# The next conv tile's first block ahead of each output projection, and the second norm's channel sum on VectorE

## The diff under test

On TensorE block 0 of tile ti + 1 is computed ahead of the output projection of tile ti, so that the loop reads: block 0, output of the tile before, blocks 1 to 7. The sum of squares of the next tile moves from behind block 7 to ahead of block 3 (ahead of block 6 in the first tile). For all tiles but the last, seven additions on VectorE (`dve_A_sum`) add up the eight chunks of squares, and one ones-matmul ahead of block 4 takes the place of eight ahead of block 3. The squares are taken in two halves, so the additions can begin while the output projection runs. `A_h` becomes two buffers, and `A_y` gets a second slot for its chunk 0. The order of work on ScalarE and VectorE is laid out anew to fit: the eight additions of the output (`add`) now stand behind block 0 of the next tile, the norm of the next tile moves from the output projection into blocks 3 to 7, the second norm into blocks 4 to 7 and into block 0 and the output projection one tile later. Addresses of other buffers shift. The core of the diff:

```diff
-        A_h = at(149984, "A_h", [128, KC, AW], BF16)
-        A_y = at(157312, "A_y", [128, KC, AW], BF16)
...
+        A_h = [at(149248, "A_h0", [128, KC, AW], BF16), at(221920, "A_h1", [128, KC, AW], BF16)]
+        A_y = at(156576, "A_y", [128, KC + 1, AW - 2], BF16)
...
+        def a_hi(i):
+            return 0 if i == NA - 1 else (i + 1) % 2
+
         def a_hn(i):
-            return packed(A_h, a_sz[i])
+            return packed(A_h[a_hi(i)], a_sz[i])
+
+        def wait_h_out(e, i):
+            e.wait_ge(a_ho[a_hi(i)], 16 * sum(a_hi(j) == a_hi(i) for j in range(i + 1)))
+
+        def a_y(ti, c):
+            return A_y[:, KC if c == 0 and ti % 2 else c, 0:a_sz[ti]]
...
-            e.wait_ge(a_sq2, i + 1)
-            e.wait_ge(a_ln, min(i + 2, NA))
-            if i == NA - 1:
+            e.wait_ge(a_sq2, 2 * i + 1)
+            e.wait_ge(a_ln, min(i + 3, NA))
+            if i >= NA - 2:
                 e.wait_ge(a_ln2, i)
+            if i < NA - 1:
+                e.wait_ge(a_ch, 7 * (i + 1))
+                e.matmul(bank[7][:, 0:a_sz[i]], lhsT=ones[:, :], rhs=a_hn(i)[:, 0, :], start=True, stop=True).then_inc(a_st2, 1)
+                return
...
-                if i >= 2:
-                    e.wait_ge(a_ln2, i - 1)
+                if i >= 3:
+                    e.wait_ge(a_ln2, i - 2)
...
-            stats(0)
-            for ti in range(NA):
-                T = a_sz[ti]
-                W = T + 2
-                for q in range(24):
-                    if ti and q == 9:
+            def project(ti, k):
+                W = a_sz[ti] + 2
+                if ti == 0 and k in (0, 1, 2, 4, 6):
+                    e.wait_ge(a_wci[(0, 1, 2, 2, 3, 3, 4, 4)[k]], 16)
+                for j in range(3):
+                    if ti and (k, j) == (4, 0):
                         pe_A_stats2(e, ti - 1)
-                    u = 24 * ti + q
-                    k, j = q // 3, q % 3
-                    if ti == 0 and j == 0 and k in (0, 1, 2, 4, 6):
-                        e.wait_ge(a_wci[(0, 1, 2, 2, 3, 3, 4, 4)[k]], 16)
+                    if ti + 1 < NA and (k, j) == ((3, 0) if ti else (6, 0)):
+                        stats(ti + 1)
+                    u = 24 * ti + 3 * k + j
                     if u >= 5:
                         proj_bank_free(u - 5)
                     for c in range(KC):
-                        if q == 0:
+                        if k == 0 and j == 0:
                             e.wait_ge(a_xn, 8 * ti + c + 1)
                         mm = e.matmul(bank[u % 5][:, 0:W], lhsT=A_wci[:, k, c, j * 128:(j + 1) * 128], rhs=A_xn[ti % 2][:, c, 0:W],
                                       start=(c == 0), stop=(c == KC - 1))
                     mm.then_inc(a_pj, 1)
-                if ti + 1 < NA:
-                    stats(ti + 1)
+
+            def output(ti):
+                T = a_sz[ti]
                 if ti == 0:
                     e.wait_ge(a_wco, 16)
                 for oc in range(KC):
...
                     for c in range(KC):
                         if oc == 0:
                             e.wait_ge(a_yd, 8 * ti + c + 1)
-                        mm = e.matmul(bank[5 + v % 2][:, 0:T], lhsT=A_wco[:, c, oc * 128:(oc + 1) * 128], rhs=A_y[:, c, 0:T],
+                        mm = e.matmul(bank[5 + v % 2][:, 0:T], lhsT=A_wco[:, c, oc * 128:(oc + 1) * 128], rhs=a_y(ti, c),
                                       start=(c == 0), stop=(c == KC - 1))
                     mm.then_inc(a_op, 1)
+
+            stats(0)
+            for ti in range(NA):
+                project(ti, 0)
+                if ti:
+                    output(ti - 1)
+                for k in range(1, KC):
+                    project(ti, k)
+            output(NA - 1)
...
-        def act_A_sq2(e, i):
-            e.wait_ge(a_rd, 8 * i + 8)
-            if i:
-                e.wait_ge(a_ho, 16 * i)
-            e.activation(out=a_hn(i), in_=A_x[i % 3][:, :, 1:a_sz[i] + 1], func=AF.Square).then_inc(a_sq2, 1)
+        def act_A_sq2(e, i, h):
+            if h != 1 and i >= 2:
+                wait_h_out(e, i - 1 if i == NA - 1 else i - 2)
+            e.wait_ge(a_rd, 8 * i + (4 if h == 0 else 8))
+            lo, hi = ((0, 4), (4, 8), (0, 8))[h]
+            e.activation(out=a_hn(i)[:, lo:hi, :], in_=A_x[i % 3][:, lo:hi, 1:a_sz[i] + 1], func=AF.Square).then_inc(a_sq2, 1)
...
                 for k in range(KC):
                     copy_c(k)
+                    if ti and k == 1:
+                        act_A_sq2(e, ti - 1, 1)
+                    if ti and k == 3 and ti + 1 < NA:
+                        fin(ti + 1)
                     tap(k)
+                    if ti and k == 3:
+                        act_A_fin2(e, ti - 1)
                     if ti == 2:
                         if k == 0:
                             e.wait_ge(c_bias, 16)
                         e.activation(out=A_eb[:, 3 * k:3 * k + 3, :], in_=A_bias[:, 3 * k:3 * k + 3, :], func=AF.Exp).then_inc(c_eb, 1)
                     if ti and k == 0:
-                        act_A_sq2(e, ti - 1)
-                    if ti and k == 2:
-                        act_A_fin2(e, ti - 1)
-                    if k == 3 and ti + 1 < NA:
-                        sq(ti + 1)
-                if ti + 1 < NA:
-                    fin(ti + 1)
+                        act_A_sq2(e, ti - 1, 0)
+                        if ti + 1 < NA:
+                            sq(ti + 1)
+                        store(ti - 1)
+                    if ti == 0 and k == 3:
+                        sq(1)
+                    if ti == 0 and k == 5:
+                        fin(1)
+            wait_h_out(e, NA - 3)
             store(NA - 1)
...
+        def dve_A_sum(e, i, k):
+
+            h = a_hn(i)
+            T = a_sz[i]
+            e.wait_ge(a_sq2, 2 * i + (1 if k < 3 else 2))
+            if k:
+                e.wait_ge(a_ch, 7 * i + k)
+            e.tensor_tensor(out=h[:, 0, :] if k == 6 else A_rstd2[:, 0:T], in0=h[:, 0, :] if k == 0 else A_rstd2[:, 0:T],
+                            in1=h[:, k + 1, :], op=ALU.add).then_inc(a_ch, 1)
...
+            def add(i, oc):
+                T = a_sz[i]
+                x = A_x[i % 3][:, oc, 1:T + 1]
+                e.wait_ge(a_op, 8 * i + oc + 1)
+                e.tensor_tensor(out=x, in0=bank[5 + (8 * i + oc) % 2][:, 0:T], in1=x, op=ALU.add).then_inc(a_rd, 1)
...
-                for k in range(KC):
-                    gate(k)
-
-                    if ti and 3 <= k < 7:
-                        dve_A_norm2(e, ti - 1, (2 * k - 6,))
-                    conv(k)
-                    if ti and 3 <= k < 7:
-                        dve_A_norm2(e, ti - 1, (2 * k - 5,))
-                for oc in range(KC):
-                    if ti + 1 < NA:
-                        apply(ti + 1, oc)
-                    e.wait_ge(a_op, 8 * ti + oc + 1)
-                    e.tensor_tensor(out=xw[:, oc, 1:T + 1], in0=bank[5 + (8 * ti + oc) % 2][:, 0:T], in1=xw[:, oc, 1:T + 1],
-                                    op=ALU.add).then_inc(a_rd, 1)
+                    e.tensor_tensor(out=a_y(ti, k), in0=bank[(3 * n + 2) % 5][:, 1:T + 1], in1=t[:, 0:T], op=ALU.mult).then_inc(a_yd, 1)
+                second = ti >= 2
+                nxt = ti + 1 < NA
+                gate(0)
+                if second:
+                    dve_A_norm2(e, ti - 2, (5,))
+                conv(0)
+                if ti:
+                    for oc in range(KC):
+                        add(ti - 1, oc)
+                        if second and oc < 2:
+                            dve_A_norm2(e, ti - 2, (6 + oc,))
+                        if oc >= 5:
+                            dve_A_sum(e, ti - 1, oc - 5)
+                if ti == 4:
+
+                    e.wait_ge(c_ebo, 16)
+                    e.memset(FB[0]["xn"][:, :, 0:1], 0.0).then_inc(FB[0]["s_halo"], 1)
+                if ti == 5:
+                    e.wait_ge(a_end, 1)
+                    e.tensor_copy(out=FB[0]["xn"][:, :, m_sz[0] + 1:m_sz[0] + 2], in_=A_ends[:, :, 0:1]).then_inc(FB[0]["s_halo"], 1)
+                gate(1)
+                conv(1)
+                if ti == 0:
+                    for k in range(2, 6):
+                        gate(k)
+                        conv(k)
+                    apply(1, 0)
+                    apply(1, 1)
+                    gate(6)
+                    apply(1, 2)
+                    conv(6)
+                    apply(1, 3)
+                    apply(1, 4)
+                    gate(7)
+                    for c in (5, 6, 7):
+                        apply(1, c)
+                    conv(7)
+                    continue
+                dve_A_sum(e, ti - 1, 3)
+                dve_A_sum(e, ti - 1, 4)
+                gate(2)
+                dve_A_sum(e, ti - 1, 5)
+                conv(2)
+                dve_A_sum(e, ti - 1, 6)
+                gate(3)
+                if nxt:
+                    apply(ti + 1, 0)
+                conv(3)
+                if nxt:
```

(78 more changed lines are left out.)

## The program it belongs to

```python
def rmsnorm(x, w):
    xf = x.astype(jnp.float32)
    y = xf * lax.rsqrt(jnp.mean(xf * xf, axis=-1, keepdims=True) + EPS)
    return (y * w.astype(jnp.float32)).astype(x.dtype)

def short_conv_mixer(xn, w_in, conv_w, w_out):
    b_g, c_g, h = jnp.split(xn @ w_in, 3, axis=-1)
    return (b_g * dwconv3(c_g * h, conv_w)) @ w_out      # dwconv3: centred, 3 taps, per channel

# layer 0
h = rmsnorm(x, norm_w[0, 0])
x = x + short_conv_mixer(h, conv_in[0], conv_w[0], conv_out[0])
h = rmsnorm(x, norm_w[0, 1])                             # the second norm
x = x + conv_ffn(h, ffn_up[0], ffn_conv_w[0], ffn_conv_b[0], ffn_down[0])
```

## Where the time went without the edit

| what | before |
|---|---|
| median of 3 runs | 3120.8 us (3119.14 to 3146.54) |
| the profiled execution's own time | 3120.02 us |
| its span, slowest of 8 cores | 3118.2 us (cores 3114.3 to 3118.2) |
| PE busy | 3055.5 us, 98% |
| DVE busy | 1877.4 us, 60% |
| ACT busy | 1187.4 us, 38% |
| POOL busy | 529.0 us, 17% |
| chain that ended last | PE 94%, DVE 2%, ACT 1%, issue 1%, DMA 1% |

### One profiled run, no edit

How to read it: one execution, slowest core, us unless ns; L and a number is a source line. 1 busy time by engine, 2 the same in 40 slices (tenths; PEclk the granted TensorE clock), 3 DMA queues, 4 the chain that set the end, 5 groups by cost and what they waited for, 6 DMA issues and landing times.

```text
span 3118.2 us, 54435 instructions; the slowest of 8 cores (3114.3 to 3118.2 us)
## 1 busy us (share of the span) xinstructions
PE 3055.5 (98%) x18808; PEld 1689.6 (54%) x18808; DVE 1877.4 (60%) x2902; ACT 1187.4 (38%) x1824; POOL 529.0 (17%) x726
## 2 busy tenths in 40 slices
PE   6999999999999999999999999998999999999998
PEld 2454444555455545555777777664555545554556
DVE  3666666662486258614466665667775587548744
ACT  2343333440344044402455454556442354224421
POOL 0000000000000000002666666673000000000000
PEclk9999999999999999999999999999999999999999
DMA  9343131554256435543101010141635566444523
GB/s 195 112 115 115 61 133 50 104 128 100 51 129 173 89 56 135 150 110 113 22 17 30 15 31 14 23 116 35 130 76 132 117 98 154 132 109 88 149 71 73
DMA packets 68168, 292.32 MB, mean 94 GB/s; under 512 B 10304, under 2 KB 43968, under 8 KB 48704
## 3 DMA queue, kind: packets, MB, share of 16 engines
q0 software_dynamic: 16224, 124.26, 22.6%
q1 hardware_dynamic: 49968, 147.35, 14.8%
q10 hardware_dynamic: 1712, 17.23, 1.4%
HBM read 329.93 MB, written 81.58 MB: 132 GB/s over the span
## 4 chain that ended last, share of the span: by engine, by line
PE 94%; DVE 2%; ACT 1%; issue 1%; DMA 1%; POOL 0%; another core or an unknown queue 0%; DVEq 0%; ACTq 0%; SPq 0%; POOLq 0%
PE bank L922 19%; PE bank L930 19%; PE bank L952 16%; PE bank L836 11%; PE bank L1131 10%; PE bank L1138 5%; PE bank L850 4%; PE bank L1007 3%; PE bank L1163 2%; PE bank L1189 2%; PE bank L1078 1%; DMA vecs_sb<-vecs 1%; PE bank L812 0%; PE bank L797 0%; DVE C_hn L1707 0%
## 5 line engine op out<-in xcount | busy, mean ns | idle before, releaser
L922 PE MATMUL bank<-F_xn,F_w 128*128 128x458 bf16 (+2 forms) x3168 | 677.2, 357 | 5.5 <-DVE F_t L1749 3.7
L930 PE MATMUL bank<-F_xn,F_w 128*128 128x456 bf16 (+2 forms) x3168 | 676.1, 357 | 0.0
L952 PE MATMUL bank<-F_a,F_wd 128*128 128x456 bf16 (+2 forms) x2640 | 512.3, 355 | 0.0
L922 PEld LDWEIGHTS bank<-F_xn,F_w 128*128 128x128 bf16 x3168 | 309.1, 98 | 311.1 <-issue 14.2
L930 PEld LDWEIGHTS bank<-F_xn,F_w 128*128 128x128 bf16 x3168 | 310.0, 98 | 301.4
L1396 ACT ACTIVATE F_t<-F_t 128x456 f32<-128x456 f32 x378 | 220.2, 582 | 597.3 <-DVE F_t L1749 597.1
L952 PEld LDWEIGHTS bank<-F_a,F_wd 128*128 128x128 bf16 x2640 | 257.2, 97 | 250.3
L1788 DVE TENSOR_TENSOR F_a<-bank,F_t 128x456 bf16<-128x456 f32 x378 | 238.7, 631 | 224.4 <-ACT F_t L1396 222.0
L1131 PE MATMUL bank<-C_hn,C_w 128*128 128x512 bf16 x1536 | 360.7, 379 | 2.3 <-DVE C_kt L1932 2.3
L836 PE MATMUL bank<-A_xn,A_wci 128*128 128x458 bf16 (+2 forms) x1728 | 343.6, 358 | 3.5 <-DVE A_xn L1637 3.0
L445 POOL DMA_DIRECT2D F_w<-ffn_up x66 | 35.0, 531 | 1633.9 <-PE bank L930 1440.5
(11 more groups left out here) (143 smaller groups left out, 2615.6 us busy)
## 6 DMA issues: line engine op xcount, KB each, us to landing
F_w<-ffn_up POOLq DMA_DIRECT2D x66, 1024.0 KB, 9.2
F_wd<-ffn_down POOLq DMA_DIRECT2D x24, 1408.0 KB, 11.8
F_x<-x_d SPq DMA_DIRECT2D x15, 1832.0 KB, 8.0
x_d<-A_x ACTq DMA_DIRECT2D x9, 1832.0 KB, 5.8
x_d<-F_x SPq DMA_DIRECT2D x9, 1832.0 KB, 9.6
A_x<-x_tiles SPq DMA_DIRECT2D x8, 1832.0 KB, 11.3
x_d<-D_xs SPq DMA_DIRECT2D x6, 1832.0 KB, 6.7
C_w<-attn_qkv POOLq DMA_DIRECT2D x12, 768.0 KB, 7.8
```

The costliest lines, as they stand in the source:

```text
L922: mm = e.matmul(bank[cu % 2][:, 0:n + 2], lhsT=w[:, c, q * 128:(q + 1) * 128], rhs=b["xn"][:, c, m0:m0 + n + 2], start=(c == 0), stop=(c = ...
L930: mm = e.matmul(bank[UB[cu % 3]][:, 0:n], lhsT=w[:, c, (2 + q) * 128:(3 + q) * 128], rhs=b["xn"][:, c, 1 + m0:1 + m0 + n], start=(c == 0), ...
L952: mm = e.matmul(bank[DB[u % 3]][:, 0:n], lhsT=b["wd"][wn % 2][:, c, q * 128:(q + 1) * 128], rhs=b["a"][:, c, m0:m0 + n], start=(c == 0), s ...
```

## Timing with the edit

Faster: a run takes 0.63% less time than it did.

| | before | after |
|---|---|---|
| median of 20 runs | 3146.61 us (3119.14 to 3562.23) | 3127.12 us (3117.83 to 3685.8) |
| ratio to before, 95% interval | | 0.9937 (0.9923 to 0.9952) |
| profiled execution's own time | 3120.02 us | 3126.39 us |
| its span, slowest of 8 cores | 3118.2 us (3114.3 to 3118.2) | 3124.8 us (3105.8 to 3124.8) |
| PE busy | 3055.5 us, 18808 matmuls | 3046.0 us, 18752 matmuls |

The ratio has to be read with the kernel before in view. In this measurement 16 of its 20 runs took 3144.9 to 3148.4 us and two took 3119 and 3121 us, as did its profiled execution; in later runs on two chips it took 3121 to 3125 us, but for three single runs. Times from here on leave out runs in which a die's granted clock lay at 0.97 or less beside 0.997 (3217 us and more); single runs at 3140 to 3153 us, with one die at 0.983 to 0.988, are named where they count.

What follows compares the result with a forecast made beforehand. The prediction took TensorE to bound the kernel in the first stage. Its terms summed as 3120.8 - 10.9 - 7.4 + 2 = 3104.5 us, given as 3105 us with a range of 3098 to 3115 us.

Steps and rivals of the forecast that it cites:

- 56 ones-matmuls less, 10.9 us: First stage, TensorE: seven of eight ones-matmuls go in each of eight tiles, 56 at 0.194 us, winning 10.9 us.
- Block 0 fills the wait for the output weights, and the clock stays, 7.4 us: First tile's output projection: second tile's block 0 fills most of the 6.57 us wait; 7.4 us won, 4.7 if clock falls.
- New waits, 2 us in all: First stage, mostly third tile: VectorE's tighter order and late input loads holding ScalarE cost 2 us in all.
- a slack of well under a microsecond: At ScalarE's square of the late-loaded input: well under a microsecond of slack before the five banks run out.
- The strongest way to the other side: First stage: late loads hold ScalarE, then banks, 3 us in eight tiles, 24 against 18.3 won: 3127 us; no separate chance.

## Afterwards

### Why the prediction was wrong

The prediction was 3105 us, 3098 to 3115 us; measured were 3127.12 us in the median and 3118 to 3132 us in the single runs, so that even the fastest lies above the range. Its starting point, the kernel before at 3120.8 us, stands for that kernel's lower level.

The main cause: the load of an input is now issued inside the output projection, 3.6 us before ScalarE reaches the square of that input, where it had 34.7 us of room before. The load takes 8.6 to 14.0 us, so ScalarE stands there for 33 to 50 us by core over six tiles, with the copy of the next block behind it; TensorE then waits for its banks and for the channel sum. With that square moved behind block 1's copy and tap in ScalarE's program, and nothing else, the kernel took 3109 us, 12.9 us under the kernel before on the same chip. The changed kernel, on another chip, took 3123.3 and 3127.6 us beside 3123.8 us of the kernel before.

- **56 ones-matmuls less, 10.9 us.** TensorE has exactly 56 matmuls fewer (18808 to 18752), at 0.194 us each. The term held. But the last addition came so late behind a held-up ScalarE that TensorE waited 10.9 us for it on the slowest core (that it is the same number is chance); on the fastest it was 2.4 us. With TensorE summing all chunks and the loads still late the kernel took 3121 to 3122 us beside 3122 us of the kernel before, no more than with the additions.
- **Block 0 fills the wait for the output weights, and the clock stays, 7.4 us.** It held. On core 3, which the prediction was read from, the wait of 6.57 us is gone, the 64 matmuls of the output projection take 12.73 instead of 15.33 us, and the granted clock from 30 to 86 us is 1.00 where it was 0.91. With block 2 of the second tile done, this core is 7.5 us ahead of the kernel before (95.12 against 102.59 us); the others are 5.6 to 7.6 us ahead. The Trainium skill says under "TensorE: Matmul & The Clock Gate", part 1, that an idle TensorE falls back from 2.4 to 1.2 GHz; the trace of the kernel before agrees, by the 15.33 us behind 6.57 us of idle.
- **New waits, 2 us in all.** This is the step that failed. It allowed 2 us for everything that the tighter order and the late input load would cost TensorE. The place was right: the late load, ScalarE at its square, the copy behind it. The size was not: the new waits were 21.6 us on the slowest core of the profiled execution (10.9 for the channel sum, 5.7 for the output's banks, 5.0 for the copy), 18.3 us on the slowest in a second profile, and 7.8 us on the fastest (5.4 and 2.4). The prediction put no length on the load and no number on its room, only a slack of well under a microsecond. On core 2 ScalarE waited 5.5 us a tile, and the copy and the sum cost TensorE only 2.4 us in all; beyond that TensorE lost about 0.8 us for each further microsecond. That is an estimate from the cores with the least and the most wait: 16.9 us more of ScalarE's wait for loads went with 13.5 us more of TensorE's waits for the copy and the sum. And the time is that of the worst of eight cores: their spans were 3105.8 to 3124.8 us.
- **The output's banks.** They are part of these waits, and the prediction did not name them. The third group of an output projection waits for the first addition to `A_x`, which stands behind block 0's taps on VectorE: 3.6 us even with seven eighths of the input loads left out, 5.7 us with them. Putting that addition ahead of the taps made it 8.1 us, since then the second addition came late.
- **The strongest way to the other side**, late loads that hold up ScalarE and the banks by 3 us in each of eight tiles and end at 3127 us, is what came. Its mechanism is the one that was measured; that the median is 3127.12 us is partly luck, since six tiles wait for a load and not eight, 3.6 us of the 21.6 us stay without the late loads, and the clock took its part. It got no chance of its own: 3127 us lies within 1%, which had 0.95, and yet outside the range. It belonged into the range, whose upper end was 3115 us.

Two cores can be followed to the end of the stage. Core 2 was 7.0 us ahead with block 2 of the second tile done; 10.9 us of matmuls more, less 5.4 and 2.4 us of the new waits and 0.3 us of a longer wait for `A_y`, make 9.8 us, and its FFN starts 8.6 us earlier. Core 1 was 7.2 us ahead; with 10.9 us more, less 21.6 us of new waits, 0.3 us for `A_y` and 1.7 us of lower clock (eight matmuls in 3.21 us, 0.40 us each instead of 0.194), it should be 5.5 us late, and its FFN starts 8.2 us later. So 1.2 and 2.7 us are not accounted for.

Why ScalarE cannot do the copy in the meantime: it works off its program in order, as the timeline shows, 10.35 us idle while a full bank waits. The Trainium skill says the same under "PSUM — Partial Sum Buffer", section "Engine vs sequencer instructions", which calls the queues of ScalarE, VectorE and GpSimdE strict FIFO.

The measured ratio of 0.9937 is nearer to the forecast, half a per cent less, than the time is, but not for its reasons: it compares with a kernel before that stood at 3146 us in most runs. On another chip the changed kernel took 3123.3 and 3127.6 us beside 3122.9 to 3125.1 us of the kernel before, so the gain did not show there. Why the kernel before kept to the higher level in the first set of runs and the changed one did not stays open; none of the traces is of an execution at that level.

### What to carry to other kernels

When a change lets a buffer come free later, follow it to the load that waits for it, and from there to the instruction that first needs the data: on an engine that works in order everything behind that instruction is as late as the load. Price such a place by the latest load on the worst core, not by an average, and put the instruction as late in the engine's program as its own consumer allows; here that took the changed kernel from level with the kernel before, or up to 4 us above it, to 13 us below it without touching a single matmul. It is also worth asking for the room of a load, from its issue to its first use, in both orders: here it went from 34.7 to 3.6 us while the load took 11.6 us in both. Work moved off the bounding engine is won only if its result comes back before that engine asks for it.

### What the runs showed of the hardware that was not expected

In one execution of the same program on all cores, the loads of 1832 KB had a median of 8.7 us from issue to landing on two cores and 11.6 us on another, and ScalarE's waits for six of them summed to 33.2 us on one core and 50.1 us on another.

Waits of the same length left TensorE at different clocks. On core 1 a wait of 2.80 us was followed by eight matmuls in 3.21 us, the lower level (a granted clock of 0.97 over the stretch from 198 to 254 us), while its five waits of 2.04 to 2.10 us, one in an earlier and four in later tiles, left the clock at 1.00. But on core 6 of the same execution eight matmuls took 2.94 us behind a wait of 2.07 us, and on core 0 a wait of 2.06 us was followed by 120 matmuls in 25.24 us, where core 1 took 23.4 to 23.8 us for them:

```profile
211.55 0.35 PE L809 MATMUL bank<-A_h,ones_sb 128*128 128x454 bf16 x1 [2.06 <-DVE A_h L1666]
211.74 25.24 PE L850 MATMUL bank<-A_xn,A_wci 128*128 128x458 bf16 x120
```

So a wait of 2 us cost up to 1.8 us more behind it than its own line shows.

An addition on VectorE of an f32 and a bf16 operand in SBUF took 0.62 us for 454 columns, as long as one that reads a bank, 0.63 us.
